# Moved rows at multiples of 256 bytes, and a gated recurrence in four chunks of 128 tokens

## The chip, the cores and the metric

The kernel runs on one core of one Trainium2 chip. The metric is the time of one execution on the device in microseconds (us), as the median of several runs. Beside it stands a profile of one execution, taken by the hardware.

## What is computed

A block of a language model for 512 tokens of width 1024, in fp32. The input is normalised and multiplied by one wide matrix, whose columns feed two branches and two gates:

```
h = rmsnorm(x);  a_q, a_k, a_v, a_z, i_q, i_k, i_w, b_q, b_k, b_v, b_z, b_o, b_i, b_f, g_a, g_b = split(h @ w_in)
branch a: scores of 16 index heads pick 128 keys for each query; softmax attention over these, 8 heads of 64
branch b: q, k = silu(causal_conv(b_q, b_k)); a gated recurrence, 4 heads of 128, then head norm:
  C_new = decay * C + sum_s wk[s] k[s] v[s]^T          (state, and likewise a vector n)
  num   = w_inter * (q C) + (q k^T * P) v              (P: decays between tokens of one chunk, causal)
  h     = num / max(|den|, exp(-m))
out = rmsnorm(x + (sigmoid(g_a) * y_a + sigmoid(g_b) * y_b) @ w_out)
```

The reference runs the recurrence in chunks of 64 tokens. In exact arithmetic the result does not depend on the length of the chunk.

## The kernel before

Every large product is made of three passes on TensorE (`three`, lines 1421 to 1426): both operands are split into a rounded part and a remainder (`w_hi`, `w_lo`, `h_hi`, `h_lo`), and hi x hi, hi x lo and lo x hi are added in one bank. These passes read their operands as fp32r. One operand of a pass is loaded as weights, 128 columns; the other one is moved through the array, a row in each partition, up to 512 columns or 2048 bytes. Plain fp32 products (the recurrence: lines 1495 and 1505) are two instructions each in the profile; a turn (transpose) is one instruction, with the identity as the moved row.

The input matrix is worked through in 43 units, one bank of 512 columns each: `small`, then `iq0`, `iq1`, `aq`, `ak`, `bq`, `bk`, `bv`, `av`, `bo`, `bz`, `az`. A unit is 24 passes in four quarters of six. The order of everything else is written out by hand: `plan` puts side jobs at places, where place 4u + q is the end of quarter q of unit u, and each engine walks through the same list and takes its part of each job. After the units come eight rounds of gates and branch products, and then the product with `w_out`.

Weights come by SP's queue into a ring of three raw slots; ScalarE rounds them (line 857), GpSimd subtracts (line 514). VectorE, beside its part of the jobs, convolves the units of `bq` and `bk` out of their banks (line 1192; the bank is used again two units later) and picks the best keys in rounds of eight (lines 1181 and 1182), which also stand at places.

The recurrence before is not chunked: each head is one causal square of 512 x 512. With p the first place of `av` plus four times the head, job `qk_b` (h, j) stands at p + j: TensorE multiplies keys of tile j with all queries from tile j on (512, 384, 256 or 128 columns); ScalarE makes the decays for them by one exponential (line 913); GpSimd cuts the diagonal tile causal (line 757); VectorE multiplies the two into `sp` (line 1232). Job `pv_b` (h, i) at p + 4 + i adds the products of `sp` with `v_b` over the tiles j up to i, 129 columns each (128 values and a one, which gives the denominator), and ScalarE copies the bank into `cell` (line 918).

Memory is laid out by hand: `zone` gives out consecutive stretches from `top`, which is the program's first free byte, 16481, rounded up to a multiple of 32: 16512, which is 128 past a multiple of 256. The zones of `h_hi`, `h_lo`, `w_raw`, `w_hi`, `w_lo`, the small constants (3328 bytes), and those after them up to `z_g1` are multiples of 256 long; the rows moved from them begin at multiples of 512 bytes within their zones. `v_b` lies at the start of `z_g1`, with rows of 516 bytes.

Of the kernel before, what the change touches and what calls it, by code (L numbers as in the profile page):

```python
# [19 lines left out]
ALU = mybir.AluOpType  # L20
ACT = mybir.ActivationFunctionType
# [4 lines left out]
P = 128  # L26
# [5 lines left out]
IDX_HEADS, IDX_DIM = 16, 64  # L32
QUAD = 4
B_HEADS, B_DIM = 4, 128
CONV_WIDTH = 4
# [75 lines left out]
def plan():  # L111


    at = {}

    def put(p, *job):
        at.setdefault(p, []).append(job)

    first = {g: first_quarter(g) for g in GROUPS}
    put(first["iq0"], "small_tok")  # L120
    put(first["iq0"] + 3, "ik_chan")
    put(first["iq0"] + 8, "gate_rows", 1)
    put(first["iq0"] + 8, "gate_rows", 0)
    put(first["iq1"] + 3, "gate_cols")
    for n, u in enumerate(STAGED):
        put(4 * UNIT[u] + 4 + 2, "stage_chan", n)

    for s in range(len(SCORES)):
        put(score_place(s), "score", s)

    for h in range(B_HEADS):
        p = first["av"] + 4 * h
        put(p, "qk_b", h, 0)
        put(p + 1, "qk_b", h, 1)
        put(p + 2, "qk_b", h, 2)
        put(p + 3, "qk_b", h, 3)
        for i in range(TILES):
            put(p + 4 + i, "pv_b", h, i)

    for p in range(len(ATTN) + 4):  # L140
        q = attn_place(p)
        if p >= 6 and p % QUAD == 2:
            put(q, "pv_a", p // QUAD - 1)
        if 2 <= p < len(ATTN) + 2:
            put(q, "probs_chan", p - 2)
        if p < len(ATTN):
            put(q, "qk_a", p)
    for j in range(TILES):
        put(first["bz"] + 4 * j + 7, "out_b_chan", j)
        if j < TILES - 1:  # L150
            put(first["az"] + 4 * j + 6, "out_a_chan", j)
    return at, first
# [13 lines left out]
           "probs_chan": "tr", "out_a_chan": "tr", "out_b_chan": "tr",  # L166
           "score": "q", "qk_b": "q", "qk_a": "q", "pv_b": "o", "pv_a": "o"}


def fills():  # L170
# [3 lines left out]
    bank, before, order = {}, {}, {}  # L174
    for job in [job for p in sorted(SIDE) for job in SIDE[p]] + [LAST_SIDE]:
        order[job] = len(order)
# [43 lines left out]
def hybrid_kernel(nc, x, norm_g, w_in, conv_w, conv_b, b_igate, b_fgate, head_norm_g,  # L220
                  w_branch_a, w_branch_b, w_out, final_norm_g, ident_d, rope_d, out):
    ctx = ExitStack()
    with ctx:
# [3 lines left out]

        top = [(nc.sbuf_base + 31) // 32 * 32]

# [20 lines left out]
        z_f = zone(16384)  # L250
        z_g1 = zone(8256)
        z_g2 = zone(8256)
# [9 lines left out]
        def const(name, shape, dt=F32):  # L262
            size = 4
            for n in shape[1:]:
                size *= n
            t = at(name, shape, dt, o[0])
            o[0] += (size + 31) // 32 * 32
            assert o[0] <= z_const + 3328
            return t
# [14 lines left out]
        eps_col = const("eps_col", [P, 2])  # L284
        gate_tok = const("gate_tok", [P, 2, TILES, B_HEADS])
        en_m = const("en_m", [P, TILES, B_HEADS])
        top8 = const("top8", [P, TILES, 8])
# [18 lines left out]
        ik_lo = at("ik_lo", [P, SEQ], F32R, z_a + 12288)  # L306
        PACKED = P * TILES * (TILES + 1) // 2
        sp = at("sp", [P, 2, PACKED], F32, z_a)
        decay = at("decay", [P, 2, SEQ], F32, z_a + 10240)
        norm_b_row = at("norm_b_row", [P, WIDTH], F32, z_norm_b)  # L310
# [115 lines left out]
        sp_made = sem("sp_made")  # L426
        cell_made = sem("cell_made")
        gate_t_made = sem("gate_t_made")
        bo_scaled = sem("bo_scaled")
# [96 lines left out]
        def wait_read(eng, job):  # L526
# [17 lines left out]
            elif kind == "qk_b":  # L544
                eng.wait_ge(sp_made, job[1] * TILES + job[2] + 1)
            elif kind == "pv_b":
                eng.wait_ge(cell_made, job[1] * TILES + job[2] + 1)
            elif kind == "qk_a":
# [167 lines left out]
        def _(pool):  # L716
# [15 lines left out]
            def side(p):  # L732
                if p == first_quarter("bo"):

                    wait_full(pool, ("qk_b", B_HEADS - 1, TILES - 1))
                    pool.wait_ge(lo_by_pool, sum(1 for m in range(group_slot("bz") + 1) if m not in DVE_SLOTS))
# [13 lines left out]
                for job in SIDE.get(p, []):  # L750
                    if job[0] == "qk_b":
                        h, j = job[1:]
                        e = h * TILES + j

                        pool.wait_ge(decay_made, e + 1)
                        d = decay[:, e % 2, 0:P]
                        pool.affine_select(out=d, in_=d, compare_op=ALU.is_ge, fill=0.0, base=0,
                                           pattern=[[1, P]], channel_multiplier=-1).then_inc(decay_cut, 1)

# [67 lines left out]
        def _(act):  # L827
# [41 lines left out]
            def job_side(job):  # L869
# [26 lines left out]
                elif kind == "score":  # L896
# [8 lines left out]
                elif kind == "qk_b":  # L905

                    h, j = job[1:]
                    e = h * TILES + j
                    if e == 0:
                        act.wait_ge(neg_m_spread, 16 * B_HEADS)  # L910
                    if e >= 2:
                        act.wait_ge(sp_made, e - 1)
                    act.activation(decay[:, e % 2, 0:SEQ - j * P], neg_m_all[:, h, j * P:SEQ], ACT.Exp,
                                   bias=gate_tok[:, 0, j, h:h + 1]).then_inc(decay_made, 1)
                elif kind == "pv_b":
                    h, i = job[1:]
                    wait_full(act, job)
                    act.activation(cell[:, i, h, :], bank_of(job)[:, 0:B_DIM + 1], ACT.Copy)\
                        .then_inc(cell_made, 1)
                elif kind == "qk_a":  # L920
# [53 lines left out]
            def split_queries(i):  # L974

                if i == 0:
                    wait_full(act, ("qk_b", B_HEADS - 1, TILES - 1))
                if i >= 2:
# [90 lines left out]
        def _(dve):  # L1069
# [128 lines left out]

            def packed(j):

                return P * (TILES * j - j * (j - 1) // 2)

            def job_side(job):
# [20 lines left out]
                elif kind == "qk_b":  # L1224
                    h, j = job[1:]
                    e = h * TILES + j
                    w = SEQ - j * P
                    wait_full(dve, job)
                    dve.wait_ge(decay_cut, e + 1)
                    if h >= 2 and j == 0:  # L1230
                        wait_full(dve, ("pv_b", h - 2, TILES - 1))
                    dve.scalar_tensor_tensor(out=sp[:, h % 2, packed(j):packed(j) + w], in0=bank_of(job)[:, 0:w],
                                             scalar=float(B_DIM) ** -0.5, in1=decay[:, e % 2, 0:w],
                                             op0=ALU.mult, op1=ALU.mult).then_inc(sp_made, 1)
                elif kind == "qk_a":
# [50 lines left out]
            def cell_scale():  # L1286

                wait_read(dve, ("pv_b", B_HEADS - 1, TILES - 1))
                dve.wait_ge(en_made, 1)
# [130 lines left out]
        def _(pe):  # L1420
# [26 lines left out]
            def side(job):  # L1447
                kind = job[0]
                bank = bank_of(job)
                if BEFORE[job] is not None:  # L1450
# [27 lines left out]
                elif kind == "score":  # L1478
# [10 lines left out]
                    pe.matmul(bank[:, 0:w], queries, ik_hi[:, 0:w], start=True, stop=False)  # L1489
                    ins = pe.matmul(bank[:, 0:w], queries, ik_lo[:, 0:w], start=False, stop=True)  # L1490
                elif kind == "qk_b":
                    h, j = job[1:]
                    if j == 0:
                        pe.wait_ge(qk_b_ready, 2 * B_HEADS if h == 0 else 1)
                    ins = pe.matmul(bank[:, 0:SEQ - j * P], qk_b[:, B_HEADS + h, j * P:(j + 1) * P],  # L1495
                                    qk_b[:, h, j * P:SEQ], start=True, stop=True)
                elif kind == "pv_b":
                    h, i = job[1:]
                    wait_read(pe, ("qk_b", h, i))
                    if h == 0 and i == 0:  # L1500
                        pe.wait_ge(v_ones_made, 1)
                        pe.wait_ge(relu_used, len(SCORES))
                    for j in range(i + 1):
                        c = P * (TILES * j - j * (j - 1) // 2) + (i - j) * P
                        ins = pe.matmul(bank[:, 0:B_DIM + 1], sp[:, h % 2, c:c + P], v_b[:, j, h, :],  # L1505
                                        start=(j == 0), stop=(j == i))
                elif kind == "qk_a":
# [162 lines left out]
```

## Time and profile before

| | |
|---|---|
| median of 3 runs | 509.18 us (509.06 to 509.45) |
| the profiled execution | 509.23 us, span 507.5 us, 6790 instructions |
| TensorE busy | 497.2 us, 98% of the span |
| VectorE, ScalarE, GpSimd busy | 260.0, 236.2, 214.6 us |
| moved by DMA | 48.94 MB, 96 GB/s |
| granted TensorE clock | 0.999 of 2.4 GHz |

The profile names engines PE (TensorE's passes), PEld (its weight loads), DVE (VectorE), ACT (ScalarE), POOL (GpSimd) and SP. The span runs from the first to the last instruction. The duration of a pass includes its way through the array, and passes overlap; how fast they follow each other is read from their starts. In the names of a pass the moved operand stands ahead of the one loaded as weights.

### The profile page before, as it was taken

Reading aid. Unit: us, or ns where it says so; the run is one execution under the profiler, and the core shown is the slowest. Engines: PE = TensorE matmul, PEld = TensorE weight load, DVE = VectorE, ACT = ScalarE, POOL = GpSimd, SP = SyncE. Lnnn points to the kernel's source line nnn. Section 1 sums busy time; section 2 is a strip of 40 time slices with the busy share of each in tenths; the row PEclk is TensorE's granted clock in tenths of the full one; section 3 lists DMA queues with packets and bytes.
Section 4 is the critical chain, followed back from the end, with each engine's and each line's share of the span. In section 5 each row is a group of like instructions: output and inputs, shape, how many; then the busy total and the mean of one; then the engine's idle time right before and its main releaser. Section 6 shows DMA issues by size and latency. Waiting matters only on the chain.

```text
span 507.5 us, 6790 instructions
## 1 busy us (share of the span) xinstructions
PE 497.2 (98%) x2506; PEld 411.2 (81%) x2506; DVE 260.0 (51%) x568; ACT 236.2 (47%) x417; POOL 214.6 (42%) x142
## 2 busy tenths in 40 slices
PE   7999999999999999999999999999999999999995
PEld 6688888888888887888878878888888888887885
DVE  3875777877999925524555467541111011125433
ACT  6756755655543434454677653323321333142322
POOL 1675131333345344346577443156434653373000
PEclk9999999999999999999999999999999999999999
DMA  8644432222242342112122121143234426444111
GB/s 286 196 142 124 134 88 68 84 63 67 79 125 83 96 132 83 43 43 83 43 83 52 41 76 43 43 124 84 58 109 124 119 51 204 125 131 159 41 54 72
DMA packets 44841, 48.94 MB, mean 96 GB/s; under 512 B 4996, under 2 KB 30212, under 8 KB 44808
## 3 DMA queue, kind: packets, MB, share of 16 engines
q1 hardware_dynamic: 43944, 47.65, 32.0%
q10 hardware_dynamic: 864, 0.86, 0.5%
q8 instruction: 20, 0.33, 0.3%
q14 instruction: 13, 0.11, 0.1%
HBM read 46.40 MB, written 2.11 MB: 96 GB/s over the span
## 4 chain that ended last, share of the span: by engine, by line
PE 94%; DMA 2%; SPq 1%; POOL 1%; ACT 1%; DVE 1%; issue 1%; DVEq 0%
PE pj L1424 24%; PE pj L1426 23%; PE pj L1425 23%; DMA w_raw<-in_w_in 2%; PE ob L1536 2%; PE tr L1525 2%; PE ob L1505 2%; PE qb L1495 2%; PE qb L1490 2%; PE qb L1489 2%; PE qb L1426 1%; PE ob L1426 1%; PE qb L1425 1%; PE ob L1424 1%; PE ob L1425 1%; PE qb L1424 1%
## 5 line engine op out<-in xcount | busy, mean ns | idle before, releaser
L514 POOL TENSOR_TENSOR w_lo<-w_raw,w_hi 128x1024 fp32r<-128x1024 f32 x70 | 168.9, 2424 | 144.6 <-ACT w_hi L857 144.5
L1424 PE MATMUL pj<-w_hi,h_hi 128*128 128x512 f32 x272 | 112.9, 415 | 0.0
L1426 PE MATMUL pj<-w_hi,h_lo 128*128 128x512 f32 x272 | 106.8, 392 | 0.0
L1425 PE MATMUL pj<-w_lo,h_hi 128*128 128x512 f32 x272 | 106.6, 392 | 0.0
L1424 PE MATMUL pj<-h_hi,w_hi 128*128 128x512 f32 (+1 forms) x200 | 78.2, 391 | 1.0 <-DVE h_lo L1087 1.0
L857 ACT ACTIVATE w_hi<-w_raw 128x1024 fp32r<-128x1024 f32 (+1 forms) x72 | 73.5, 1045 | 10.1 <-DMA w_raw<-in_w_out 6.4
L1426 PE MATMUL pj<-h_hi,w_lo 128*128 128x512 f32 (+1 forms) x200 | 78.0, 390 | 0.0
L1425 PE MATMUL pj<-h_lo,w_hi 128*128 128x512 f32 (+1 forms) x200 | 77.9, 390 | 0.0
L1426 PEld LDWEIGHTS pj<-w_hi,h_lo 128*128 128x128 f32 x272 | 51.1, 188 | 11.3
L1424 PEld LDWEIGHTS pj<-w_hi,h_hi 128*128 128x128 f32 x272 | 51.2, 188 | 9.6 <-issue 1.1
L1425 PEld LDWEIGHTS pj<-w_lo,h_hi 128*128 128x128 f32 x272 | 51.3, 189 | 9.4 <-issue 1.0
L1381 DVE TENSOR_TENSOR prod<-qb,sig 128x512 f32<-128x512 f32 x8 | 5.5, 691 | 77.2 <-PE qb L1426 77.2
L1424 PEld LDWEIGHTS pj<-h_hi,w_hi 128*128 128x128 f32 (+1 forms) x200 | 37.3, 186 | 9.3 <-issue 1.3
L1426 PEld LDWEIGHTS pj<-h_hi,w_lo 128*128 128x128 f32 (+1 forms) x200 | 37.3, 186 | 8.1
L1425 PEld LDWEIGHTS pj<-h_lo,w_hi 128*128 128x128 f32 (+1 forms) x200 | 37.3, 187 | 8.0
L822 POOL TENSOR_TENSOR m_lo<-prod,m_hi 128x512 fp32r<-128x512 f32 x8 | 10.7, 1334 | 60.4 <-ACT m_hi L1046 60.4
L1169 DVE SCALAR_TENSOR_TENSOR score<-ob,idx_w,score 128x512 f32<-128x512 f32 (+2 forms) x45 | 27.7, 616 | 11.5 <-ACT ob L903 8.9
L903 ACT ACTIVATE ob<-qb 128x512 f32<-128x512 f32 (+2 forms) x48 | 22.0, 477 | 16.7 <-PE qb L1490 11.7
L924 ACT ACTIVATE probs<-probs,neg_max 128x128 f32<-128x128 f32 (+3 forms) x32 | 18.0, 562 | 23.3 <-DVE neg_max L1244 23.1
L1253 DVE COPY probs_t<-tr 128x128 f32<-128x128 f32 (+3 forms) x32 | 15.7, 489 | 22.6 <-PE tr L1525 22.6
L1181 DVE MAX8 top<-score 128x8 f32<-128x512 f32 (+2 forms) x48 | 26.7, 557 | 0.9
L1046 ACT ACTIVATE m_hi<-prod 128x512 fp32r<-128x512 f32 x8 | 5.1, 632 | 47.4 <-DVE prod L1384 47.4
(201 smaller groups left out, 814.5 us busy)
## 6 DMA issues: line engine op xcount, KB each, us to landing
w_raw<-in_w_in SPq DMA_DIRECT2D x60, 512.0 KB, 3.6
w_raw<-in_w_out SPq DMA_DIRECT2D x5, 512.0 KB, 3.6
x_tok<-in_x SPq DMA_DIRECT2D x4, 512.0 KB, 5.1
w_raw<-in_w_branch_a SPq DMA_DIRECT2D x8, 256.0 KB, 2.9
w_raw<-in_w_branch_b SPq DMA_DIRECT2D x8, 256.0 KB, 3.3
x_again<-in_x SPq DMA_DIRECT2D x1, 2048.0 KB, 10.0
w_late<-in_w_out SPq DMA_DIRECT2D x3, 512.0 KB, 7.5
out<-y_norm SPq DMA_DIRECT2D x4, 320.0 KB, 2.5
```

The source lines that it names most:

```text
L514: eng.tensor_tensor(lo[:, 0:m], raw_slot(n)[:, 0:m], hi[:, 0:m].bitcast(F32), ALU.subtract).then_inc(lo_by_dve if n in DVE_SLOTS else lo_b ...
L822: pool.tensor_tensor(m_lo[:, c, :], prod[:, c % 2, 0, :], m_hi[:, c, :].bitcast(F32), ALU.subtract)\
L857: act.activation(split_slot(n)[0][:, 0:m], raw_slot(n)[:, 0:m], ACT.Copy).then_inc(hi_made, 1)
L903: act.activation(ob[s % RELUS][:, 0:w], bank_of(job)[:, 0:w], ACT.Relu, scale=float(IDX_DIM) ** -0.5).then_inc(relu_made, 1)
L924: act.activation(probs[:, s % 2, 0:w], probs[:, s % 2, 0:w], ACT.Exp, scale=-1.0, bias=neg_max[:, s:s + 1], accum_out=p_sum[:, s:s + 1])\
L1169: ins = dve.scalar_tensor_tensor(out=acc, in0=ob[s % RELUS][:, 0:w], scalar=wt, in1=acc, op0=ALU.mult, op1=ALU.add)
L1181: link(dve.max(top8[:, i, :], acc))
L1253: dve.tensor_copy(probs_t[:, s % QUAD, 0:w], bank_of(job)[:, 0:w]).then_inc(probs_t_made, 1)
L1424: pe.matmul(bank, a_hi, b_hi, start=first, stop=False)
L1425: pe.matmul(bank, a_hi, b_lo, start=False, stop=False)
L1426: return pe.matmul(bank, a_lo, b_hi, start=False, stop=last)
L1489: pe.matmul(bank[:, 0:w], queries, ik_hi[:, 0:w], start=True, stop=False)
```

## The change

Two things. First, `top` begins at a multiple of 256 (16640), the small constants move behind `z_g1`, and `v_b` begins 192 bytes into its zone. So each row that an fp32r pass moves begins at a multiple of 256 bytes; rows of `v_b` begin at 192 to 252 past one, those of the new `state` at 224 to 244.

Second, the recurrence goes in four chunks of 128 tokens. For each head the keys are turned (`kt_b`), and scaled per token by ScalarE (`k_tok`); products with `v_b` give what each of the first three chunks adds to the state (`state_b`), and VectorE carries the states forward. Scores (`qk_b`) are made within chunks alone, 4 x 128 columns, and multiplied by decays of one row of 512. The values of a chunk (`pv_b`, two chunks to a bank) are scores times values plus queries, scaled by `e_row`, times the state before the chunk. The exponentials and the cut (`decay_b`) stand two places ahead of the scores; small factors (`scales_in`, `scales`) are made during `bv`. TensorE takes no part in these three.

```diff
+LINE = 256
 def plan():
     for h in range(B_HEADS):
         p = first["av"] + 4 * h
-        put(p, "qk_b", h, 0)
-        put(p + 1, "qk_b", h, 1)
-        put(p + 2, "qk_b", h, 2)
-        put(p + 3, "qk_b", h, 3)
-        for i in range(TILES):
-            put(p + 4 + i, "pv_b", h, i)
+        put(p - 2, "decay_b", h)
+        put(p, "kt_b", h)
+        put(p, "qk_b", h)
+        put(p + 2, "state_b", h)
+        put(p + 4, "pv_b", h, 0)
+        put(p + 5, "pv_b", h, 1)
+    put(first["bv"] + 2, "scales_in")
+    put(first["bv"] + 6, "scales")
...
-        top = [(nc.sbuf_base + 31) // 32 * 32]
+        top = [(nc.sbuf_base + LINE - 1) // LINE * LINE]
...
-        z_const = zone(3328)
...
-        z_g1 = zone(8256)
+        z_g1 = zone(8448)
+        z_const = zone(3488)
...
-        v_b = at("v_b", [P, TILES, B_HEADS, B_DIM + 1], F32, z_g1)
+        v_b = at("v_b", [P, TILES, B_HEADS, B_DIM + 1], F32, z_g1 + LINE - 64)
...
 # GpSimd
-                    wait_full(pool, ("qk_b", B_HEADS - 1, TILES - 1))
+                    wait_full(pool, ("pv_b", B_HEADS - 1, 1))
...
+                    if job[0] == "decay_b":
+                        pool.wait_ge(decay_made, h + 1)
+                        d = decay[:, h % 2, :].rearrange("p (c t) -> p c t", t=P)
+                        pool.affine_select(out=d, in_=d, ..., pattern=[[0, TILES], [1, P]], channel_multiplier=-1)
...
 # ScalarE
+                elif kind == "decay_b":
+                    if h >= 2:
+                        act.wait_ge(sp_made, h - 1)
+                    for j in range(TILES):
+                        ins = act.activation(decay[:, h % 2, t], neg_m_all[:, h, t], ACT.Exp, bias=gate_tok[:, 0, j, h:h + 1])
+                    ins.then_inc(decay_made, 1)
+                    if h >= 2:
+                        act.wait_ge(q_e_made, h - 1)
+                    for j in range(1, TILES):
+                        ins = act.activation(e_row[:, h % 2, (j - 1) * P:j * P], neg_m_all[:, h, j * P:(j + 1) * P],
+                                             ACT.Exp, bias=m_end[:, j - 1, h:h + 1])
+                    ins.then_inc(e_row_made, 1)
+                elif kind == "kt_b":
+                    wait_full(act, job)
+                    for c in range(TILES - 1):
+                        ins = act.activation(k_tok[:, h % 2, c, :], bank_of(job)[:, c * P:(c + 1) * P], ACT.Copy, scale=chunk_w[:, c, h:h + 1])
+                    ins.then_inc(k_tok_made, 1)
                 elif kind == "pv_b":
-                    act.activation(cell[:, i, h, :], bank_of(job)[:, 0:B_DIM + 1], ACT.Copy)
+                    act.activation(cell[:, 2 * g:2 * g + 2, h, :], bank_of(job)[:, 0:2 * (B_DIM + 1)]..., ACT.Copy)
...
 # VectorE
                 elif kind == "qk_b":
+                    dve.wait_ge(decay_cut, h + 1)
+                    dve.scalar_tensor_tensor(out=sp[:, h % 2, :], in0=bank_of(job)[:, :], ..., in1=decay[:, h % 2, :])
+                    dve.wait_ge(e_row_made, h + 1)
+                    dve.scalar_tensor_tensor(out=q_e[:, h % 2, :], in0=qk_b[:, h, P:SEQ], ..., in1=e_row[:, h % 2, :])
+                elif kind == "state_b":
+                    wait_full(dve, job)
+                    link(dve.tensor_copy(state[:, h % 2, 0, :], kv[:, 0, :]))
+                    for c in range(1, TILES - 1):
+                        ins = dve.scalar_tensor_tensor(out=state[:, h % 2, c, :], in0=state[:, h % 2, c - 1, :],
+                                                       scalar=chunk_w[:, TILES - 2 + c, h:h + 1], in1=kv[:, c, :], op0=ALU.mult, op1=ALU.add)
...
 # TensorE
+                elif kind == "kt_b":
+                    for c in range(TILES - 1):
+                        ins = pe.transpose(bank[:, t], qk_b[:, B_HEADS + h, t], ident[:, :])
                 elif kind == "qk_b":
+                    for c in range(TILES):
+                        ins = pe.matmul(bank[:, t], qk_b[:, B_HEADS + h, t], qk_b[:, h, t], start=True, stop=True)
+                elif kind == "state_b":
+                    wait_read(pe, ("kt_b", h))
+                    for c in range(TILES - 1):
+                        ins = pe.matmul(bank[:, c * (B_DIM + 1):(c + 1) * (B_DIM + 1)], k_tok[:, h % 2, c, :], v_b[:, c, h, :], start=True, stop=True)
                 elif kind == "pv_b":
+                    wait_read(pe, ("qk_b", h))
+                    wait_read(pe, ("state_b", h))
+                    pe.wait_ge(q_e_made, h + 1)
+                    for c in (2 * g, 2 * g + 1):
+                        ins = pe.matmul(bank[:, cols], sp[:, h % 2, c * P:(c + 1) * P], v_b[:, c, h, :], start=True, stop=(c == 0))
+                        if c:
+                            ins = pe.matmul(bank[:, cols], q_e[:, h % 2, (c - 1) * P:c * P], state[:, h % 2, c - 1, :], start=False, stop=True)
```

## Rows read from the trace of the kernel before

**Rows 1.** The page, parts 1 and 2: busy time of each engine, granted clock by slices.
```profile
PE 497.2 (98%) x2506; PEld 411.2 (81%) x2506; DVE 260.0 (51%) x568; ACT 236.2 (47%) x417; POOL 214.6 (42%) x142
...
PEclk9999999999999999999999999999999999999999
```

**Rows 2.** What TensorE waited for: us in total, times, longest; first and last.
```profile
PE pj L1443 <- DVE x_norm L1081: 2.1, 4, 1.4
...
PE ob L1536 <- DVE probs_t L1253: 0.2, 1, 0.2
```

**Rows 3.** Timeline of PE (start, us, what): first passes of two units, 24 apart.
```profile
132.69 0.39 PE L1424 MATMUL pj<-h_hi,w_hi 128*128 128x512 f32 x1
...
138.13 0.39 PE L1424 MATMUL pj<-h_hi,w_hi 128*128 128x512 f32 x1
```

**Rows 4.** Timeline of PE: the same for 256 columns, 24 passes apart.
```profile
496.28 0.28 PE L1424 MATMUL pj<-w_hi,m_hi 128*128 128x256 f32 x1
...
499.15 0.28 PE L1424 MATMUL pj<-w_hi,m_hi 128*128 128x256 f32 x1
```

**Rows 5.** The chain that ended last, in order of time: start, us, what.
```profile
20.65 0.52 PE tr L1455 x4
...
125.56 0.44 PE tr L1477 x4
126.00 0.23 PE pj L1424
...
196.56 0.86 PE qb L1495 x2
...
198.81 0.45 PE ob L1505 x4
199.25 0.65 PE qb L1495 x2
...
201.28 0.67 PE ob L1505 x6
201.95 0.43 PE qb L1495 x2
...
203.76 0.89 PE ob L1505 x8
```

**Rows 6.** Counts of full-rate passes: windows of line 1424 alone, lines, one line's forms.
```profile
0.00:508.00 508.00, 242.44 (x608) 114.11 (x608) 1.00 0.33 96
...
L1489 PE MATMUL qb<-ik_hi,iq_parts 128*128 128x512 f32 (+2 forms) x48 | 16.7, 351 | 0.0
...
L1520 PE MATMUL qb<-k_parts,q_lo x32: 273/307/394, 237.9 to 309.6; 128*128 128x128 f32 x8, 128*128 128x256 f32 x8, 128*128 128x384 f32 x8, 128*128 128x512 f32 x8
```

**Rows 7.** Groups by line and form: count, busy us, mean ns, idle before.
```profile
L918 ACT ACTIVATE cell<-ob 128x129 f32<-128x129 f32 x16 | 4.3, 276 | 14.4 <-PE ob L1505 14.4
L913 ACT ACTIVATE decay<-neg_m_all,gate_tok 128x128 f32<-128x128 f32 x4 | 1.6, 394 | 0.0
...
L1232 DVE SCALAR_TENSOR_TENSOR sp<-qb,decay 128x512 f32<-128x512 f32 x4 | 2.8, 693 | 15.8 <-POOL decay L757 15.8
...
L514 POOL TENSOR_TENSOR w_lo<-w_raw,w_hi 128x1024 fp32r<-128x1024 f32 x70 | 168.9, 2424 | 144.6 <-ACT w_hi L857 144.5
L757 POOL TENSOR_SCALAR_AFFINE_SELECT decay<-decay 128x128 f32<-128x128 f32 x16 | 4.6, 292 | 20.6 <-ACT decay L913 20.6
```

**Rows 8.** Timeline of DVE; windows: PE, PEld, DVE, ACT, POOL busy, clock, DMA.
```profile
126.73 1.41 DVE L1221 TENSOR_TENSOR k_parts<-tr,k_parts 64x512 fp32r<-64x512 f32 x2 [2.17 <-ACT k_parts L895]
...
151.83 2.31 DVE L1192 SCALAR_TENSOR_TENSOR conv_acc<-pj,conv_w_col,conv_acc 128x509 f32<-128x509 f32 x3
...
126.70:154.20 27.50, 27.50 (x122) 22.74 (x122) 26.26 (x52) 12.77 (x16) 12.03 (x5) 1.00 0.33 95
```

**Rows 9.** Timelines of PE at 154 us and of POOL at 228 us.
```profile
154.45 0.39 PE L1424 MATMUL pj<-h_hi,w_hi 128*128 128x512 f32 x1
...
228.70 1.95 POOL L739 MEMSET q_lo<- 64x1024 f32 x2
```

More of the change, by code:

```diff
@@ L166 @@
            "probs_chan": "tr", "out_a_chan": "tr", "out_b_chan": "tr",
-           "score": "q", "qk_b": "q", "qk_a": "q", "pv_b": "o", "pv_a": "o"}
+           "score": "q", "qk_b": "q", "qk_a": "q", "pv_b": "o", "pv_a": "o", "kt_b": "tr", "state_b": "o"}
+NOT_PE = ("scales_in", "scales", "decay_b")
 def fills():
@@ L174, in fills @@
     bank, before, order = {}, {}, {}
-    for job in [job for p in sorted(SIDE) for job in SIDE[p]] + [LAST_SIDE]:
+    for job in [job for p in sorted(SIDE) for job in SIDE[p] if job[0] not in NOT_PE] + [LAST_SIDE]:
         order[job] = len(order)
@@ L1448, in side @@
                 kind = job[0]
+                if kind in NOT_PE:
+                    return
                 bank = bank_of(job)
@@ L1490, in side @@
                     ins = pe.matmul(bank[:, 0:w], queries, ik_lo[:, 0:w], start=False, stop=True)
[L1491 to L1500 removed]
+                elif kind == "kt_b":
+                    h = job[1]
+                    if h == 0:
+                        pe.wait_ge(qk_b_ready, 2 * B_HEADS)
+                    for c in range(TILES - 1):
+                        t = slice(c * P, (c + 1) * P)
+                        ins = pe.transpose(bank[:, t], qk_b[:, B_HEADS + h, t], ident[:, :])
+                elif kind == "qk_b":
+                    h = job[1]
+                    for c in range(TILES):
+                        t = slice(c * P, (c + 1) * P)
+                        ins = pe.matmul(bank[:, t], qk_b[:, B_HEADS + h, t], qk_b[:, h, t], start=True, stop=True)
+                elif kind == "state_b":
+                    h = job[1]
+                    wait_read(pe, ("kt_b", h))
+                    if h == 0:
@@ L1501, in side @@
                         pe.wait_ge(v_ones_made, 1)
                         pe.wait_ge(relu_used, len(SCORES))
[L1503 to L1506, printed above, removed]
+                    for c in range(TILES - 1):
+                        ins = pe.matmul(bank[:, c * (B_DIM + 1):(c + 1) * (B_DIM + 1)], k_tok[:, h % 2, c, :],
+                                        v_b[:, c, h, :], start=True, stop=True)
+                elif kind == "pv_b":
+                    h, g = job[1:]
+                    wait_read(pe, ("qk_b", h))
+                    wait_read(pe, ("state_b", h))
+                    pe.wait_ge(q_e_made, h + 1)
+                    for c in (2 * g, 2 * g + 1):
+                        cols = slice((c % 2) * (B_DIM + 1), (c % 2 + 1) * (B_DIM + 1))
+                        ins = pe.matmul(bank[:, cols], sp[:, h % 2, c * P:(c + 1) * P], v_b[:, c, h, :],
+                                        start=True, stop=(c == 0))
+                        if c:
+                            ins = pe.matmul(bank[:, cols], q_e[:, h % 2, (c - 1) * P:c * P], state[:, h % 2, c - 1, :],
+                                            start=False, stop=True)
```

103 lines of the change are left out of this document (67 added, 36 removed).

## The prediction

> **What bounds the kernel now.** I read the page's first two parts, then the waits of each engine, then the timeline and the chain. TensorE is busy for 497.2 of 507.5 us at full granted clock [rows 1]. Its waits for others form five groups, the longest 2.1 us for the normalised input, ahead of its first unit, the last 0.2 us for a copy of the attention stage [rows 2]. VectorE's waits in the recurrence (15.8 us ahead of the widest products alone [rows 7]) hold up nobody on TensorE. So from about 20 us to the end the time is the sum of what TensorE's passes take, and a change is worth what it takes off that sum, less any new wait.
>
> What a pass takes is read from starts, not from the 390 ns durations, which overlap. A clean unit of 24 passes over 512 columns starts at 132.69 and the next at 138.13 [rows 3]: 5.44 us, 226.7 ns a pass. A unit of 24 passes over 256 columns takes 2.87 us [rows 4], 119.6 ns. So 256 columns more cost 107.1 ns, which is one column a cycle at 2.4 GHz, and a fixed part of 12.5 to 13.3 ns is left: 512 columns alone would be 213.3. At 2.4 GHz 13.3 ns are 32 cycles. The passes of plain fp32 (the recurrence, the turns) run at half that rate and show another fixed part: 0.86 us for two of 512, 0.89 for eight of 129, 0.44 for four turns [rows 5] are 430, 111 and 110 ns against 426.7, 107.5 and 106.7 at two cycles a column, 3.3 to 3.8 ns each. Every pass of either kind loads weights of its own, so that alone does not make 13.
>
> **The addresses.** Before, the zones start at byte 16512, 128 past a multiple of 256; all zones ahead of the small constants and v_b are multiples of 256 long, so each full-rate row begins 128 bytes, that is 32 columns, past a multiple. The change moves all of them to multiples. The fixed part of 32 cycles equals those 32 columns, as if the row were read from (or to) a whole block of 256 bytes at one column a cycle; at half rate the reading would run ahead and hide it. The trace can't prove it, since no full-rate row there starts elsewhere. What an aligned pass would cost lies between 213.3 ns (nothing fixed) and 217.1 (the 3.8 of the half-rate passes): 9.6 to 13.3 ns gained. I take 10.5, near the half-rate rows, since those are passes of the same engine. If the address is not the cause, the gain is 0.
>
> The Trainium skill (TensorE: Matmul & The Clock Gate, "Back-to-back issue gap") gives N/2.4 + 2.5 ns for a pass, 215.8 for 512 columns; rows 3 show 226.7, so the trace does not agree with it here. By the page's price an aligned pass would gain 10.9 ns and the sum below would be 0.8 us better.
>
> Count: 608 passes on each of lines 1424 to 1426, 48 on each of 1489 and 1490, 32 on each of 1519 and 1520, of which 8 each are only 128 wide and are left out [rows 6]: 1824 + 96 + 48 = 1968. Thirty of them run before 20.65 us [rows 5], where the first weights and the small columns' copy set the pace. 1938 x 10.5 = 20.3 us.
>
> **The recurrence.** Before, each head takes 0.86 + 0.65 + 0.43 + 0.22 (half the 0.43) for the scores and 0.22 (half the 0.45) + 0.45 + 0.67 + 0.89 for the values [rows 5], 4.39 us. After: 4 products of 128 columns in two passes each (8 x 0.11), 3 state products (6 x 0.111), 7 value products (14 x 0.111), 3 turns (0.33): 0.88 + 0.67 + 1.55 + 0.33 = 3.43. Saved 0.96 a head, 3.8 in all.
>
> New on the other engines, per head, from [rows 7]. ScalarE: seven exponentials of 128 columns at 0.394 (2.76), three key copies at most 0.276 each (0.83), two double cell copies at 0.28 to 0.55; VectorE: one product of 512 columns (0.693), one of 384 between 0.29 and 0.69, a copy and two steps of 129 columns (about 0.9); GpSimd: one cut over 512 columns, between 0.292 and 4 x 0.292, I take 1.0. A head's four quarters last 4 x 1.30 + 3.43 = 8.6 us on TensorE; none of the three engines is filled. What matters is the new handoffs. Turned keys are ready 4.36 us before the state products want them (0.88 + 1.30 + 0.88 + 1.30); ScalarE needs 0.83, or 3.6 with all seven exponentials queued in front. The state products end 2.6 us before the first value product wants the states, VectorE needs 0.9, and the order puts each selection round behind the state step. The row-scaled queries have 6.75 us; even with one w_lo subtraction of 2.42 in front on GpSimd the two products end after 3.7. So I cost the handoffs at nothing. If that cover is gone, queued behind a late state on TensorE are the value products and the next unit. The small scales on both engines come 12 to 14 quarters early, in time that nobody waits for. No DMA is added or moved, and SP's queue is the same. GpSimd's zeroing of q_lo now waits for the last value product, two quarters later; queued behind it are its subtractions for the attention queries and the next weights. It starts at 228.70 now [rows 9], 4.2 us after its unit began; the product would end 1.30 + 0.67 + 1.30 + 0.88 = 4.2 us after the unit's start, so it is not later.
>
> **What comes late next.** A faster TensorE runs into VectorE where that is full. From 126.7 VectorE works without a gap to 154.14, the end of the convolution whose bank the unit at 154.45 needs [rows 8, 9]. TensorE's own work from 126.00 [rows 5] to 154.45 is 126 passes and shrinks by 1.3 us to 27.1; VectorE still needs 28.1. Loss: 1.0 us. In the attention stage, where a wait of 0.2 us shows already [rows 2], I allow 0.5.
>
> **Sum.** The profiled execution took 509.23 us (span 507.5 and 1.7 around it), 0.05 above the median of 509.18, so no correction. 509.2 - 20.3 - 3.8 + 1.0 + 0.5 = 486.6; forecast 486.6. Its own range: with 9.6 ns a pass 488.3, with 13.3 ns 25.8 - 3.8 of the recurrence kept and waits of 2.0, that is 481.6; 481 to 490.
>
> **Rivals.** (1) The start address buys nothing: the 32 cycles belong to a full-rate pass as such. For it: every full-rate row in the trace has them, whatever its tile. Against it: the half-rate passes with the same weight loads have only 8 to 9, and the number is just the offset. Then the recurrence alone counts: 505.4. The Trainium skill speaks for this one (SBUF — State Buffer, "Specifications (TRN2)": lines of 16 bytes; a start 128 past a multiple of 256 is on one already); no row here shows a 16-byte line. Chance 0.18.
> (2) The other engines swallow a part: in the whole stretch from 126 to 170 us VectorE, and from 232 to 325 us the attention's chain, keep today's pace. About 190 and 310 passes (44 us at 226.7 ns; ten and a half units and 48 score passes) then gain nothing, 5.3 us instead of the 1.5 allowed: 490.4, up to 494 if the recurrence's stage joins. For it: VectorE 26.26 of 27.5 us busy [rows 8]. Against it: only one convolution stands within 0.4 us of TensorE, and past 180 us VectorE has room. Chance 0.06.
> (3) Slower: where a row begins does matter, but a start on the block's edge is the bad one, because every row, weight tile and copy then begins at the same place of a block. If that doubles the fixed part to 26 ns, 1938 x 13 = 25 us more, 531 after the recurrence's 3.8; it decides from 2 ns a pass (3.8/1938). Against it: the value rows already begin at 0 to 60 bytes past the others, and their passes all take 111 ns [rows 5]; but those are at half rate. Chance 0.04.
>
> **How the numbers follow.** Forecast 0.72, rivals 0.18, 0.06 and 0.04. The range holds the forecast's own and rival 2, 0.78 together less their tails; to leave out no more than 0.2 it must reach rival 1: 481 to 506. A measurement tells 0.2%, 1.0 us, from no change. The forecast and rivals 1 and 2 are faster, but a loss of 3 us in new waits would bring rival 1 to the same: faster 0.94, same 0.02, slower 0.04.
>
> **What would show it.** Right: a clean unit of 24 passes takes about 5.19 us instead of 5.44 and a 256-wide pass about 109 ns; a unit with a head of the recurrence 8.6 us instead of 9.8 (5.44 + 4.39); TensorE waits about 1 us for a convolution in the stage of bk. Wrong: 5.44 again (rival 1), many waits of TensorE on VectorE or ScalarE (rival 2, or a handoff that I costed at nothing), or more than 5.44 (rival 3).

## The result and the profile after

The changed kernel takes 505.24 us (505.01 to 505.35, 4 runs) beside 509.25 us of the kernel before on the same chip: a ratio of 0.9921, 95% interval 0.9909 to 0.9934, so 4.0 us faster. A second series, e11_change_again, gave 505.15 beside 509.32, 0.9918 (0.9903 to 0.9933). The forecast was 486.6 us, 22.6 less; 505.4 was the time of rival 1, in which the start address buys nothing.

What answers to [rows 1] is the first part of the page:

```profile
PE 494.5 (98%) x2518; PEld 411.6 (82%) x2518; DVE 261.4 (52%) x575; ACT 239.2 (47%) x434; POOL 213.0 (42%) x130
```

And to [rows 2], the waits of TensorE (operation and line, what it waited for: us in total, times, longest):

```profile
PE pj L1500 <- POOL score L749: 1.3, 1, 1.3
...
PE pj L1505 <- DVE x_norm L1123: 0.8, 3, 0.3
...
PE ob L1617 <- DVE probs_t L1315: 0.2, 1, 0.2
```

TensorE is still busy 98% of a span of 503.6 us, and none of its waits lies in the recurrence: the missing 18 us are in no wait. (The wait for the normalised input, at the start, is 0.8 us instead of 2.1, but by 132 us this kernel is no earlier than the one before.) They are in the passes. The timeline of TensorE, first passes of two clean units as in [rows 3], now with every moved row at a multiple of 256 bytes, and eight triples of 256 columns as in [rows 4]:

```profile
132.78 0.39 PE L1486 MATMUL pj<-h_hi,w_hi 128*128 128x512 f32 x1
...
138.22 0.39 PE L1486 MATMUL pj<-h_hi,w_hi 128*128 128x512 f32 x1
...
494.98 0.28 PE L1486 MATMUL pj<-w_hi,m_hi 128*128 128x256 f32 x1
...
497.86 0.28 PE L1486 MATMUL pj<-w_hi,m_hi 128*128 128x256 f32 x1
```

5.44 us for 24 passes and 2.88 for 24 half as wide, what they were before, to within a hundredth of a microsecond. The 4.0 us come from the recurrence. The chain that ended last, in order of time (start, us, what), from the turns of one head's keys to its last values:

```profile
188.71 0.33 PE tr L1561 x3
189.03 0.89 PE qb L1566 x8
...
192.68 0.67 PE ob L1574 x6
...
196.12 0.45 PE ob L1583 x4
196.56 0.22 PE ob L1586 x2
196.79 0.33 PE tr L1561 x3
...
199.40 0.22 PE ob L1583 x2
...
200.07 0.22 PE ob L1586 x2
...
205.77 0.33 PE tr L1561 x3
```

The head at 188.71 has its turns (0.33), scores (0.89) and state products (0.67) there, the values of its first two chunks at 196.12 (0.67) and of the last two at 199.40 (0.89): 3.45 us, where the forecast had 3.43 and [rows 5] show 4.39. Four heads save 3.8 us. From the turns at 196.79 to those at 205.77, one unit and one head, are 8.98 us, not the 8.6 of the forecast, since the unit's 24 passes are no shorter (8.98 less 3.45 are 5.53).

### The profile page after: what moved, and what is told of

Its sections match the earlier page's. It is cut to its first block, busy times and chain, and to the rows that moved or that the text cites. A ratio compares the mean times of both kernels' runs of the same rounds, so it can differ in the third digit from the quotient of the medians.

```text
span 503.6 us, 6823 instructions
## 1 busy us (share of the span) xinstructions
PE 494.5 (98%) x2518; PEld 411.6 (82%) x2518; DVE 261.4 (52%) x575; ACT 239.2 (47%) x434; POOL 213.0 (42%) x130
## 4 chain that ended last, share of the span: by engine, by line
PE 94%; DMA 2%; SPq 1%; POOL 1%; ACT 1%; DVE 1%; issue 1%; DVEq 0%
PE pj L1486 24%; PE pj L1487 24%; PE pj L1488 24%; DMA w_raw<-in_w_in 2%; PE ob L1617 2%; PE tr L1606 2%; PE qb L1554 2%; PE qb L1553 2%; PE ob L1487 1%; PE qb L1487 1%; PE ob L1488 1%; PE qb L1488 1%; PE ob L1486 1%; PE qb L1486 1%; PE tr L1541 1%; PE qb L1601 1%
## 5 line engine op out<-in xcount | busy, mean ns | idle before, releaser
L1486 PE MATMUL pj<-w_hi,h_hi 128*128 128x512 f32 x272 | 109.6, 403 | 0.0
L1315 DVE COPY probs_t<-tr 128x128 f32<-128x128 f32 (+3 forms) x32 | 15.6, 489 | 22.6 <-PE tr L1606 22.6
```

What stands on the lines that cost most here:

```text
L1315: dve.tensor_copy(probs_t[:, s % QUAD, 0:w], bank_of(job)[:, 0:w]).then_inc(probs_t_made, 1)
L1486: pe.matmul(bank, a_hi, b_hi, start=first, stop=False)
```

## The experiments

**Each part alone.** Three kernels: the kernel before with its first byte at a multiple of 256; the changed kernel with its first byte 128 past one, as before; the kernel before with rows that begin 160 past one.

```diff
 # e1_align_alone, on the kernel before
-        top = [(nc.sbuf_base + 31) // 32 * 32]
+        top = [(nc.sbuf_base + 255) // 256 * 256]
 # e2_chunks_alone, on the changed kernel
-        top = [(nc.sbuf_base + LINE - 1) // LINE * LINE]
+        top = [(nc.sbuf_base + 31) // 32 * 32]
 # e3_start_32, on the kernel before
+        top = [(nc.sbuf_base + 31) // 32 * 32 + 32]
```

> The kernel before with its zones moved by 128 bytes, so that the rows of full-rate passes begin at multiples of 256; the recurrence as before. Theory P (address buys nothing): 509.2 us, same within 0.2%. Theory A (address buys, but the chunked recurrence or the moved constants ate it): below 495, up to 20 us faster.

> The changed kernel with its zones moved back by 128 bytes, so that rows begin 128 past a multiple of 256 as before; the recurrence in chunks. Theory P: 505.2 us, as the whole change, all of its 4.0 us from the recurrence. Theory A: slower than the whole change, at least 1 us.

> The kernel before with its zones moved by 32 bytes, so that rows begin 160 past a multiple of 256, in the middle of a stretch of 64 bytes. Theory P: 509.2 us. Rival (starts matter, but at a smaller step than 128 bytes, so that neither kernel shows it): slower than before by more than 1 us.

Measured: the alignment alone 508.92 us, ratio 0.9994 (0.9985 to 1.0003); the chunks alone 505.38, 0.9924 (0.9912 to 0.9937); the start at 160 bytes 509.16, 1.0001 (0.9992 to 1.0009). A clean unit takes 5.44 us in all three; these are two of its first passes in e1_align_alone, 24 passes apart:

```profile
132.60 0.39 PE L1424 MATMUL pj<-h_hi,w_hi 128*128 128x512 f32 x1
...
138.04 0.39 PE L1424 MATMUL pj<-h_hi,w_hi 128*128 128x512 f32 x1
```

So the gain is that of the recurrence, and the three starts of a moved row tried here (0, 128 and 160 bytes past a multiple of 256) have no difference in price that this kernel can show.

**What a pass costs.** To find what the 13 ns were, groups of passes were put behind the changed kernel's last product, into a free bank (they add work, and nothing else changes). The first set varies starts and types, with weights and moved row in the same tile:

```diff
+            N = range(12)
...
+            for _ in N:
+                pe.matmul(into[:, 0:512], rows[:, 0:128], rows[:, 0:512], start=True, stop=True)
...
+            for _ in N:
+                pe.matmul(into[:, 0:512], plain[:, 0:128], plain[:, 0:512], start=True, stop=True)
...
+            for _ in N:
+                pe.matmul(into[:, 0:512], half[:, 0:128], half[:, 0:512], start=True, stop=True)
```

> The changed kernel with 180 passes more behind its last product, twelve of each kind, whose results nobody reads (the time of the whole run therefore says nothing; about 40 us longer). They move rows that begin 0, 4, 32, 128 and 224 bytes past a multiple of 256, of 512 and 256 columns, with 128, 64 or 32 columns of weights, in fp32r, plain fp32 and bf16. Read: the distance of their starts. Theory P (the 32 cycles belong to a full-rate pass as such): 226.7 ns for 512 columns and 120 for 256 at every start. Theory A (the start of the row costs, and something else hides it in the kernel): 213 to 217 at 0 and 226.7 at 128. Within P: if the fixed part is the change of weights, it shrinks with 64 and 32 columns of weights, to 220 and 216.7 (a quarter of a cycle per column); if not, 226.7 stays. bf16 is left open between 215.8, which the Trainium skill gives (TensorE: Matmul & The Clock Gate, Back-to-back issue gap), and 226.7.

The timeline of TensorE; each row is one group (start, us, what). The twelve plain fp32 products are 24 instructions; L1738 and L1742 have rows that begin 128 bytes in:

```profile
521.70 10.46 PE L1736 MATMUL qb<-w_hi 128*128 128x512 f32 x24
532.00 10.46 PE L1738 MATMUL qb<-w_hi 128*128 128x512 f32 x24
542.29 2.75 PE L1740 MATMUL qb<-w_hi 128*128 128x512 bf16 x12
544.88 2.75 PE L1742 MATMUL qb<-w_hi 128*128 128x512 bf16 x12
```

From start to start, 12 bf16 passes take 2.59 us, 216 ns each: 213.3 and 2.5. 24 plain fp32 instructions take 10.30 us, 429 ns, 426.7 and 2.4. Inside the groups with an offset the passes follow each other at the same 216 and 429 ns. Only fp32r has more. Within the fp32r groups of this run, starts 32, 128 and 224 bytes in gave 233 ns a pass, 4 bytes 236, no offset 229 with a median of 227: a spread of a few ns, with no step at 256 bytes. With 64 and 32 columns of weights, 512 moved columns took 230 and 231 ns: the surplus does not shrink with the weights.

The second set of groups, 24 passes each, varies the columns, with 32 and with 128 columns of weights, and then the start again:

```diff
+                pe.matmul(into[0:32, 0:448], held[:, 0:32], rows[:, 0:448], start=True, stop=True)
...
+                pe.matmul(into[0:128, 0:448], held[:, 0:128], rows[:, 0:448], start=True, stop=True)
```

> The changed kernel with groups of 24 passes behind its last product, whose results nobody reads (the time of the whole run says nothing). Weights and moved rows now lie in different tiles. fp32r with 32 and with 128 columns of weights, moved rows of 512, 448, 384, 320, 256, 192 and 128 columns; fp32r rows of 512 that begin 0, 4, 16, 32, 64, 128 and 192 bytes past a multiple of 256; bf16 of 512 and 256 columns. Read: the distance of starts. Theory F (a fixed part of 32 cycles for each pass): 226.7, 200.0, 173.3, 146.7, 120.0 ns, each 26.7 less, also with 32 columns of weights. Theory R (fp32r moves 16 columns in 17 cycles, and short passes with 128 columns of weights wait for their weights): 226.7, 198.3, 170.0, 141.7, 113.3, 85.0 with 32 columns of weights, and no less than about 112 with 128. Starts: nothing in either, within 3 ns, if the first probe's 236 at 4 bytes was its common tile. bf16: 215.8 and 109.

The timeline again; the shape's last number is that of the moved columns, and 128*32 means 32 columns of weights:

```profile
503.50 5.72 PE L1718 MATMUL qb<-w_hi,w_lo 128*32 128x512 f32 x24
509.06 5.03 PE L1720 MATMUL qb<-w_hi,w_lo 128*32 128x448 f32 x24
513.93 4.32 PE L1722 MATMUL qb<-w_hi,w_lo 128*32 128x384 f32 x24
518.09 3.60 PE L1724 MATMUL qb<-w_hi,w_lo 128*32 128x320 f32 x24
521.52 2.99 PE L1726 MATMUL qb<-w_hi,w_lo 128*32 128x256 f32 x24
524.35 2.28 PE L1728 MATMUL qb<-w_hi,w_lo 128*32 128x192 f32 x24
526.47 1.60 PE L1730 MATMUL qb<-w_hi,w_lo 128*32 128x128 f32 x24
527.91 5.67 PE L1732 MATMUL qb<-w_hi,w_lo 128*128 128x512 f32 x24
533.42 5.03 PE L1734 MATMUL qb<-w_hi,w_lo 128*128 128x448 f32 x24
538.28 4.35 PE L1736 MATMUL qb<-w_hi,w_lo 128*128 128x384 f32 x24
542.47 3.67 PE L1738 MATMUL qb<-w_hi,w_lo 128*128 128x320 f32 x24
545.98 3.04 PE L1740 MATMUL qb<-w_hi,w_lo 128*128 128x256 f32 x24
548.86 2.82 PE L1742 MATMUL qb<-w_hi,w_lo 128*128 128x192 f32 x24
551.52 2.81 PE L1744 MATMUL qb<-w_hi,w_lo 128*128 128x128 f32 x24
554.17 5.70 PE L1746 MATMUL qb<-w_hi,w_lo 128*128 128x512 f32 x24
559.70 5.84 PE L1748 MATMUL qb<-w_hi,w_lo 128*128 128x512 f32 x24
565.38 5.72 PE L1750 MATMUL qb<-w_hi,w_lo 128*128 128x512 f32 x24
570.94 5.75 PE L1752 MATMUL qb<-w_hi,w_lo 128*128 128x512 f32 x24
576.53 5.66 PE L1754 MATMUL qb<-w_hi,w_lo 128*128 128x512 f32 x24
582.02 5.73 PE L1756 MATMUL qb<-w_hi,w_lo 128*128 128x512 f32 x24
587.59 5.76 PE L1758 MATMUL qb<-w_hi,w_lo 128*128 128x512 f32 x24
593.20 5.35 PE L1760 MATMUL qb<-w_hi,w_lo 128*128 128x512 bf16 x24
598.39 2.78 PE L1762 MATMUL qb<-w_hi,w_lo 128*128 128x256 bf16 x24
```

Differences of starts over 24: with 32 columns of weights 448 moved columns take 203 ns and 128 take 60. That is 143 ns for 320 columns, 0.447 ns a column, and only 3 ns are left at none. One column a cycle would be 0.417. So in these groups the surplus grows with the columns. The same line gives 232 ns for 512 columns, and the group of 512 (503.50 to 509.06) took 232. Neither expected row is met: a fixed part of 32 cycles would have made 128 columns 67 ns, and 17 cycles for 16 columns come out 2 to 5 ns below each group. That 17 cycles for 16 columns would make 512 columns 226.7 ns, the clean pass of the kernel, is no evidence for them, since the groups of 512 columns spread from 228 to 237 ns and the rate measured here gives 232.

bf16 shows no such surplus: 216 ns for 512 columns, and inside the group of 256 columns 109 from start to start. With 32 columns of weights it takes the same.

The last fp32r groups (554.17 to 593.20) have rows that begin 0, 4, 16, 32, 64, 128 and 192 bytes past a multiple of 256: 230, 237, 232, 233, 229, 232 and 234 ns.

Why did the two rows of before say otherwise? With 128 columns of weights the narrow passes stop shrinking: 256 columns 120 ns, 192 and 128 columns both 111, where 32 columns of weights gave 88 and 60. At 256 columns that limit is near, but it explains little: with 32 columns of weights 256 take 118. The rest of the difference is in the wide form, 226.7 ns in the kernel and 228 to 232 in the groups that start on a multiple of 256; why the kernel's stream is quicker stays open. And for 128 columns of weights, the form of the kernel, the five widths from 512 to 256 (230, 203, 175, 146 and 120 ns) lie within 3 ns of both readings, a fixed part of 32 cycles and a rate of 0.447 ns a column. So a difference of two forms gave neither a slope nor a fixed part here, and which of them holds in the kernel's own form is not shown.

**The two places ahead.** The forecast costed the new handoffs at nothing and named their cover. Here the decays stand at the place of the scores:

```diff
-        put(p - 2, "decay_b", h)
+        put(p, "decay_b", h)
```

> The changed kernel with the exponentials and the cut of each head at the place of its scores and not two places ahead. The prediction's working (handoffs cost nothing, 6.75 us between the scores and the first value product): 505.2 us, same as the whole change, no wait of TensorE for VectorE in this stage. Rival (the two places are what keeps the gain): TensorE waits for the row-scaled queries, four times 0.5 us or more, 507 or slower.

Measured: 505.81 us (505.55 to 506.0), ratio to before 0.9934 (0.992 to 0.9948), some 0.5 us behind the change, though the two intervals overlap. The chain of this kernel has one piece that the change's has not ("issue" is time for which the profile shows no cause):

```profile
195.97 0.47 issue
196.44 0.68 PE ob L1583 x4
```

It stands ahead of the first head's value products, whose first four then take 0.68 us instead of 0.45; the other three heads have no such wait. So the two places of lead are worth about half a microsecond, at the first head alone, and the expectation of no wait was wrong by that much.

**A type without the surplus.** If the surplus belongs to fp32r, then passes in bf16 must be cheaper in the kernel too. Here both correction passes take bf16 remainders and bf16 copies of the rounded parts (so the products' remainders have fewer digits); ScalarE and GpSimd make the added copies:

```diff
...
                 pe.matmul(bank, a_hi, b_hi, start=first, stop=False)
-                pe.matmul(bank, a_hi, b_lo, start=False, stop=False)
-                return pe.matmul(bank, a_lo, b_hi, start=False, stop=last)
+                pe.matmul(bank, a_16, b_lo, start=False, stop=False)
+                return pe.matmul(bank, a_lo, b_16, start=False, stop=last)
```

> The changed kernel in which the two correction passes of each product (rounded x remainder) read bf16 copies of the rounded part and a bf16 remainder; the main pass stays fp32r. The remainders keep 8 bits instead of fp32r's, which is the only part of the computation that changes. ScalarE makes one more rounded copy of each weight slot (about 1.05 us each), GpSimd a few. 1208 passes change. If the price of 17 cycles for 16 columns belongs to fp32r (theory R): 1208 x (226.7 - 216.0) = 12.9 us less, up to 2 us of it lost in the start, where the copies come first, and to VectorE's convolutions: 492 to 495 us, clean units 5.27 us (8 x 226.7 + 16 x 216.0) instead of 5.44. Rival S (the price belongs to a stream of passes with weight loads in this kernel, whatever the type): 5.44 us a unit, 505 or slower. Rival W (TensorE faster, but ScalarE's copies or VectorE become the bound): units of 5.27 us where they are clean, and several us of TensorE's waits.

Measured: 516.17 us (513.9 to 519.14), ratio 1.0148 (1.0117 to 1.0179), slower. Two things are seen. The triple of passes in the timeline:

```profile
380.02 0.58 PE L1514 MATMUL pj<-h_hi,w_hi 128*128 128x512 f32 x1
380.44 0.39 PE L1515 MATMUL pj<-h_lo,w_lo 128*128 128x512 bf16 x1
...
380.69 0.58 PE L1514 MATMUL pj<-h_hi,w_hi 128*128 128x512 f32 x1
```

0.67 to 0.68 us, almost as with three fp32r passes (0.680), where 226.7 + 2 x 216 = 659 ns were expected: 17 to 22 ns a triple are lost where the type changes and changes back, and that is nearly all of the gain. And with the added copies (ScalarE busy 315 us instead of 239) there are more waits: TensorE is busy 96% of the span.

**The same, in order by type.** All fp32r passes of a quarter, or of a whole gate unit, stand first, then all bf16 ones:

```diff
+            def by_type(bank, pairs, first, last):
+                for x, (a, b) in enumerate(pairs):
+                    pe.matmul(bank, a[0], b[0], start=first and x == 0, stop=False)
+                for x, (a, b) in enumerate(pairs):
+                    pe.matmul(bank, a[2], b[1], start=False, stop=False)
+                    ins = pe.matmul(bank, a[1], b[2], start=False, stop=last and x == len(pairs) - 1)
...
```

> The kernel of e7_bf16_corrections (both correction passes in bf16), with the passes put in order by type: in a unit's quarter the two fp32r passes first, then the four bf16 ones; in a unit of the gates, a branch product and a unit of the output all fp32r passes first, then all bf16 ones. So a gate unit has one place where the type changes instead of eight pairs. Theory T (a bf16 pass costs 216 ns here too, and each return from one type to the other costs about 22 ns, which ate the gain in e7): a clean gate unit of 24 passes takes 8 x 226.7 + 16 x 216 + 22 = 5.29 us, a unit of four quarters 4 x (2 x 226.7 + 4 x 216 + 22) = 5.36 us, and the whole about 508 us, since the waits of e7 for the added copies (PE busy 96%) stay. Theory S (a pass costs 226.7 ns in this stream whatever its type, since each loads weights of its own): 5.44 us for both, and about 516 us as in e7.

The timeline, first passes of a gate unit and of what follows it:

```profile
349.60 2.20 PE L1520 MATMUL pj<-h_hi,w_hi 128*128 128x512 f32 x8
...
354.92 1.28 PE L1520 MATMUL pj<-h_hi,w_hi 128*128 128x512 f32 x4
```

A window early in the span, in this kernel and then in the changed one (busy time of TensorE, its weight loads, VectorE, ScalarE and GpSimd, then the granted clock of TensorE and the DMA):

```profile
20.00:60.00 40.00, 33.27 (x150) 17.52 (x151) 29.66 (x41) 28.30 (x37) 24.26 (x15) 0.91 0.40 119
...
20.00:60.00 40.00, 39.81 (x198) 32.37 (x197) 25.75 (x52) 25.92 (x39) 19.70 (x9) 1.00 0.54 158
```

A gate unit takes 5.32 us instead of 5.44: inside it the bf16 passes follow each other at 216 ns, so the type has the price, not the stream of weights. That is 0.05 us more than 8 x 226.7 and 16 x 216 ns. A price of the change of type is not shown by it: 5.32 less 16 x 216 ns leaves 233 ns for each of the eight fp32r passes, and the probe's groups of such passes alone took 228 to 234.

The forecast of the whole, 508 us, was wrong: 519.38, ratio 1.0202 (1.0168 to 1.0237). The waits grew, the longest to 5.2 us, for the last weight remainder from VectorE. And the granted clock fell with them: from 20 to 60 us, where TensorE is busy 33.27 of 40 us, its granted clock is 0.91, so for a part of that stretch it ran at the lower of its two levels, 1.2 of 2.4 GHz (from 24 to 28 us, behind 4 us in which it was busy for 1.34, the granted clock is 0.57); in the changed kernel it is 1.00.

**Only where there is room.** bf16 corrections in 14 of the 16 gate units and in the branch products alone; the rest as in the changed kernel. The remainders of `h` are rounded to bf16 in place, once the first two gate units have read them:

```diff
+TWO = range(GATE0 + 2, OUT0)
...
+                if n in TWO:
+                    act.activation(split_slot(n)[2], raw_slot(n), ACT.Copy)
...
+                    for k in range(KT):
...
+                        dve.tensor_copy(h_two[:, k - 1, 1, :] if k else h_first[:, :], h_lo[:, k, :].bitcast(F32)).then_inc(h_lo_two, 1)
```

> The changed kernel with bf16 correction passes only where ScalarE and VectorE have room: in the branch products, and in the gate units from the second round of eight on, all passes of a unit put in order by type as in e8_grouped_by_type; everything else stays fp32r. A gate unit of 24 passes took 5.32 us in e8_grouped_by_type (349.60 to 354.92) against 5.44, a branch product of 12 passes 2.67 (346.93 to 349.60) against 2.72. Theory T (a bf16 pass costs 216 ns, a change of type there and back 35 to 50 ns): 14 gate units x 0.12 + 16 branch products x 0.05 = 2.5 us less of passes than the changed kernel; ScalarE's 22 more roundings of 1.05 us and the 16 copies of h stand in a stretch where it is busy 29 of 100 us, and may cost up to 0.6 us of waits (PE busy 99.46 of 100 us in e8_grouped_by_type): about 503.2 us, between 502.7 and 504. Rival: the added roundings delay the gate weights, and TensorE waits for them as it did at 20 to 60 us of e7_bf16_corrections: 505 us or more.

Measured: 504.44 us (504.24 to 504.54), ratio 0.9909 (0.9892 to 0.9925). That is 0.8 us faster than the change, where 2.0 were expected; the first row of TensorE's waits points to where the rest went:

```profile
PE ob L1655 <- DVE probs_t L1335: 1.8, 4, 0.6
```

It is 0.2 us in the changed kernel. ScalarE's copies of the two branches' outputs are made while the attention runs; that its work on the probabilities queues behind them is the reading that the next kernel tests. It leaves these copies out, and its branch products are those of the changed kernel again; the changed kernel was timed once more beside it. Against e9_gates_by_type:

```diff
-TWO = range(GATE0 + 2, OUT0)
+TWO = [n for n in range(GATE0 + 3, OUT0) if (n - GATE0) % 3 < 2]
...
```

> As e9_gates_by_type, but the branch products stay fp32r and ScalarE makes no extra copies of the two branches' outputs; bf16 corrections, in order by type, only in the 14 gate units from the second round on. In e9_gates_by_type TensorE waited 1.8 us for probabilities in the attention stage (0.2 in the changed kernel), with ScalarE busy 56.1 instead of 53.8 of 93 us there. Theory (the extra copies queue ahead of the attention's work on ScalarE and ate the gain): 14 x 0.12 = 1.7 us less than the changed kernel and no such wait, about 503.5 us, 503.2 to 504. Rival (the waits belong to some other shift, or the roundings of the gate weights cost as much): the wait of 1.8 us stays, and about 505.

> The changed kernel as it is, timed on the same chip beside e10_gates_only: 505.2 us, as before.

Timeline of TensorE in the kernel with the gates alone, a gate unit from its first pass to the first of what follows:

```profile
360.60 2.19 PE L1512 MATMUL pj<-h_hi,w_hi 128*128 128x512 f32 x8
...
365.90 0.58 PE L1506 MATMUL qb<-oa_hi,w_hi 128*128 128x512 f32 x1
```

And its wait for the probabilities:

```profile
PE ob L1650 <- DVE probs_t L1330: 0.2, 1, 0.2
```

Measured on one chip: 503.30 us (503.25 to 503.35) beside 505.15 (504.95 to 505.19) of the change and 509.32 of the kernel before; ratio to before 0.9882 (0.9866 to 0.9899). The gate unit takes 5.30 us, and the wait is 0.2 us again. 1.85 us less than the change, where 1.7 were expected. It is the fastest kernel of this study, though the bf16 corrections of its gates keep fewer digits than fp32r ones.

## Why the prediction was wrong, and where it was right

**The step that failed** is the term of 20.3 us for the addresses, and with it the link of 32 cycles to the 32 columns of the offset. The term measured 0.3, with an interval that holds 0 (e1_align_alone). The surplus of 13 ns a pass is there, but it belongs to fp32r passes at every start that was tried; that it made 32 cycles at 512 columns, the same number as the offset, was chance. Since every row of the trace began at the same offset, the address could not be told from the type, as the forecast said; it then gave the address 0.72 for a match of numbers. Without the term, and without the two losses of 1.0 and 0.5 us that needed faster passes, the same sum gives 505.4.

The reading of [rows 3] and [rows 4] as one column a cycle and a fixed part of 12.5 to 13.3 ns was no safe ground for it either. With 32 columns of weights seven widths show a surplus that grows with the columns and leaves 3 ns; with 128, as in the kernel, the runs do not decide between the two.

**Rival 1 came true** with its time of 505.4, and with the first half of what it stated: the start address buys nothing. The second half, that the 32 cycles belong to a full-rate pass as such, holds for fp32r alone: bf16 passes, at the same rate, show 2.5 ns. The argument against it was that half-rate passes have only 8 to 9 cycles; they are of another type, and the type is what matters. The Trainium skill (SBUF — State Buffer, "Specifications (TRN2)") spoke for this rival with lines of 16 bytes. No step is seen between the starts that are multiples of 16 bytes (228 to 234 ns); a start 4 bytes off, on no such line, took 236 to 237 ns in both probes, the most of all. That agrees with the page, but it is 3 ns above the nearest group, less than the spread among the others, and does not show it.

**The price by the skill.** The Trainium skill (TensorE: Matmul & The Clock Gate, "Back-to-back issue gap") gives 215.8 ns for 512 columns as the gap of an isolated pass, and about 131 ns in a stream of weight loads and passes. The forecast held the first against a stream. The bf16 groups here are such a stream and took 215.8 and 216.3 ns, which agrees with the first figure and not with the second; fp32r (226.7) agrees with neither.

**Right:** the recurrence, 3.43 us a head forecast and 3.45 measured, 3.8 us in all, and 3.8 in the kernel that has it alone. The handoffs cost nothing. GpSimd's cut over 512 columns takes 0.718 us (1.0 was taken); VectorE's product over 384 columns takes 0.705, just above the bound of 0.69, and a key copy of ScalarE 0.365, above 0.276; TensorE waits for none of them. The cover is thinner at the first head than the 6.75 us of the forecast: without the two places ahead that head waits 0.47 us. That the median needs no correction against the profiled execution held too.

**Not tried by this result:** the losses of 1.0 us at VectorE's convolution and 0.5 us in the attention, and rival 2, needed faster passes to arise. The window of [rows 8] shows TensorE without a gap, as before. Something like the second loss did appear in e9_gates_by_type, as soon as ScalarE had more to do there. Rival 3 is refuted: a start on the block's edge is not slower (e1_align_alone).

## What to carry to other kernels

A fixed part is not to be read from two sizes: take several, and ask at each end which limit it stands near. Where one property has the same value in all rows of a trace (here the start address), a match of numbers is no evidence for it; a kernel with one changed line, or a rival with the weight that the doubt deserves, is. A cheaper operand type paid here where passes of one type stand together and where the engine that makes the copies has nothing else queued.

## What the runs showed of the hardware

- A pass that reads fp32r takes 226.7 ns for 512 columns in the kernel's stream and 228 to 237 in groups of the same pass, where bf16 takes 216 and a plain fp32 instruction 429. With 32 columns of weights the fp32r groups follow 0.447 ns a column and 3 ns: 232 ns for 512, 203 for 448, 60 for 128. bf16 takes 109 for 256.
- With 128 fp32r columns of weights a pass of 192 moved columns takes as long as one of 128: 111 ns. With 32 columns of weights they take 88 and 60.
- One fp32r and two bf16 passes in turn take 676 to 681 ns, 17 to 22 more than the single prices of 226.7 and 216 add up to. Where eight fp32r passes stand ahead of sixteen bf16 ones (5.30 and 5.32 us a gate unit), no price of the change is told apart from the spread of the fp32r passes.
- A moved fp32r row may begin at any of the multiples of 16 tried without a price above a few ns: 0, 16, 32, 64, 128, 160, 192 and 224 bytes past a multiple of 256.
- In e8_grouped_by_type, with TensorE busy 33.27 of 40 us, the granted clock was 0.91; in the changed kernel, busy 39.81 of the same 40 us, it was 1.00.
